# Six paired blocks instead of five in a down projection, with VectorE's work reordered

### What does this kernel compute?

```python
# one layer, x is (1, 2048, 1024) float32, d_ff = 2816
z = rms_norm(x, g_pre) @ w_in                 # q, k, v, u, v'
mix = concat(rms_norm(attention(q, k, v)), rms_norm(spatial_gating(u, v'))) @ w_out
x = x + rms_norm(mix, g_mix_post)
h = rms_norm(x, g_ffn_pre)
f = (silu(h @ w_gate) * (h @ w_up)) @ w_down  # w_down is 2816 x 1024
return x + rms_norm(f, g_ffn_post)
```

### What does the change do?

- Six pairs in place of five. The pieces are reordered: chunks 20 and 21, which stood last and plain, become a pair, and the pairs begin at positions 3, 5, 8, 11, 14 and 17 instead of 3, 6, 9, 12 and 16. Three plain pieces instead of four are left for behind the last pair.
- The third batch of activation sums has two pairs instead of one. Its first block is written by ScalarE when group 10 is turned (`copy_turned(10)`); TensorE's first pair waits for that copy as well.
- VectorE's list in the down projection follows the new order, with one more TD1 to TD4 and `TD_low`. `pair_sums_first(1)`, `turned_again(5)` and `pair_sums_second(1)` come before `act_lo(NG - 1)`. `split_lo(DN0 + 8)`, made ahead of `TD1(2)` before, comes behind `TD4(2)`. `mix4` moves behind the addition of M3.
- Earlier in the kernel, on VectorE, `tile_sum` moves ahead of `act_lo(0)`, and `T4(0)` and `T_low(0, "M6")` ahead of `act_lo(2)`. After the first residual, the squares of token tile 0 (`x1_squares(0)`) and one more weight split come before the transposed activations are read.

ScalarE's list in the down projection is reordered in the same way (left out here).

```diff
@@ -47,11 +47,11 @@
 DN0 = FF0 + NG * WIDE_PIECES
 NPIECES = DN0 + KF
 
-DN_SPLIT = KF - 4
-DN_CHUNK = (0, 1, 2, 12, 13, 3, 14, 15, 4, 16, 17, 5, 18, 19, 6, 7, 10, 11, 8, 9, 20, 21)
-PAIRED = (3, 6, 9, 12, 16)
-LAST_PLAIN = 15
-BATCH = (2, 2, 1)
+DN_SPLIT = KF - 3
+DN_CHUNK = (0, 1, 2, 12, 13, 14, 15, 3, 16, 17, 4, 18, 19, 5, 20, 21, 6, 10, 11, 7, 8, 9)
+PAIRED = (3, 5, 8, 11, 14, 17)
+LAST_PLAIN = 16
+BATCH = (2, 2, 2)
 PM_ORDER = ("M1", "M2", "M6", "M5", "M7", "M3", "M4")
 
 
@@ -551,7 +551,10 @@
 
             def mix_squares(t, a):
                 e.wait_ge(mm_done, 2 * t + a + 1)
-                e.wait_ge(ssm_done if t or a else ssB_done, 2 * t + a or TILES)
+                if t and a == 0:
+                    e.wait_ge(ssy_done, t)
+                else:
+                    e.wait_ge(ssm_done if t or a else ssB_done, 2 * t + a or TILES)
                 e.activation(squares[:, 0:HALF], MIX[t][:, a, :], ACT.Square, scale=D ** -0.5,
                              accum_out=ssm[:, 2 * t + a:2 * t + a + 1]).then_inc(ssm_done, 1)
 
@@ -565,7 +568,7 @@
 
             def x1_squares(t):
                 e.wait_ge(x1_done, 2 * t + 2)
-                e.wait_ge(ssy_done if t else ssm_done, t or 2 * TILES)
+                e.wait_ge(ssm_done, 2 * t + 2)
                 e.activation(squares[:, :], xtok[t][:, :], ACT.Square, scale=D ** -0.5,
                              accum_out=ssy[:, t:t + 1]).then_inc(ssy_done, 1)
 
@@ -662,13 +665,14 @@
             for t in range(TILES):
                 mix_squares(t, 0)
                 mix_squares(t, 1)
-                split_hi(FF1 + t)
+                split_hi(FF1 + 2 * t)
+                if t == 0:
+                    split_hi(FF1 + 1)
+                    x1_squares(0)
                 h2_hi(t, 0)
                 h2_hi(t, 1)
-            split_hi(FF1 + 2)
-            x1_squares(0)
+            split_hi(FF1 + 3)
             x1_squares(1)
-            split_hi(FF1 + 3)
             silu(0, 0)
             silu(0, 1)
             for p in range(FF0 + 8, FF0 + 16):
...
@@ -916,7 +923,7 @@
 
             def pair_sums_first(b):
                 a11, a21, a12, a22 = turned_blocks(b)
-                e.wait_ge(turned_copied, (2, 4, 4)[b])
+                e.wait_ge(turned_copied, (2, 4, 5)[b])
                 if b == 2:
                     e.wait_ge(turned_summed, 1)
                 pair_sum_of(b, 0, a21, a22, ALU.add)
@@ -1220,10 +1227,11 @@
                 mix_gained(t, 1)
                 x1(t, 0)
                 x1(t, 1)
-                split_lo(FF1 + t)
+                split_lo(FF1 + 2 * t)
+                if t == 0:
+                    split_lo(FF1 + 1)
                 h2_lo(t, 0)
                 h2_lo(t, 1)
-            split_lo(FF1 + 2)
             split_lo(FF1 + 3)
             gated(0, 0)
             gated(0, 1)
@@ -1233,10 +1241,10 @@
             gated(1, 1)
             for p in range(FF0 + 15, FF0 + 20):
                 split_lo(p)
+            for i in range(4):
+                tile_sum(i)
             act_lo(0)
             act_lo(1)
-            for i in range(4):
-                tile_sum(i)
             split_lo(FF0 + 20)
             gated(2, 0)
             gated(2, 1)
@@ -1257,10 +1265,10 @@
             form_lo(3)
             split_lo(SP0)
             T3(0)
+            T4(0)
+            T_low(0, "M6")
             act_lo(2)
             act_lo(3)
-            T4(0)
-            T_low(0, "M6")
             split_lo(SP0 + 1)
             T_low(0, "M5")
             gated(4, 0)
@@ -1323,60 +1331,66 @@
             split_lo(DN0 + 3)
             split_lo(DN0 + 4)
             TD_low(0)
-            split_lo(DN0 + 5)
             TD1(1)
             TD3(1)
             TD2(1)
             TD4(1)
+            split_lo(DN0 + 5)
             split_lo(DN0 + 6)
-            split_lo(DN0 + 7)
             act_lo(8)
             act_lo(9)
             gated(10, 0)
             gated(10, 1)
             TD_low(1)
+            pair_sums_first(1)
+            turned_again(5)
+            pair_sums_second(1)
             act_lo(NG - 1)
-            pair_sums_first(1)
-            pair_sums_second(1)
-            split_lo(DN0 + 8)
+            split_lo(DN0 + 7)
             pair_low(1)
-            turned_again(5)
             pair_sums_first(2)
             pair_sums_second(2)
             TD1(2)
             TD3(2)
             TD2(2)
             TD4(2)
+            split_lo(DN0 + 8)
             split_lo(DN0 + 9)
+            TD_low(2)
             split_lo(DN0 + 10)
-            TD_low(2)
-            pair_low(2)
-            split_lo(DN0 + 11)
             TD1(3)
             TD3(3)
             TD2(3)
             TD4(3)
+            split_lo(DN0 + 11)
             split_lo(DN0 + 12)
+            TD_low(3)
+            pair_low(2)
             split_lo(DN0 + 13)
-            TD_low(3)
-            split_lo(DN0 + 14)
             TD1(4)
             TD3(4)
             TD2(4)
             TD4(4)
+            split_lo(DN0 + 14)
             split_lo(DN0 + 15)
+            TD_low(4)
+            TD1(5)
+            TD3(5)
+            TD2(5)
+            TD4(5)
             split_lo(DN0 + 16)
             split_lo(DN0 + 17)
-            TD_low(4)
-            for d in range(18, KF):
+            split_lo(DN0 + 18)
+            TD_low(5)
+            for d in range(19, KF):
                 split_lo(DN0 + d)
             mix(PM_BANK["M2"], PM_BANK["M2"], mix1, 2, 0)
             mix(mix2[:, :], PM_BANK["M6"], mix1, 3, 0)
             mix(mix3[:, :], PM_BANK["M5"], mix2, 4, 2)
-            mix(mix4[:, :], PM_BANK["M7"], mix2, 5, 2)
             mix(PM_BANK["M3"], PM_BANK["M3"], mix3, 6, 3)
-            mix(PM_BANK["M4"], PM_BANK["M4"], mix4, 7, 4)
-            mix(mix5[:, :], PM_BANK["M5"], mix4, 7, 4)
+            mix(mix4[:, :], PM_BANK["M7"], mix2, 6, 2)
+            mix(PM_BANK["M4"], PM_BANK["M4"], mix4, 7, 5)
+            mix(mix5[:, :], PM_BANK["M5"], mix4, 7, 5)
             mix(V56[:, 1, :], V56[:, 1, :], mix5, 7, 7)
             for t in range(TILES):
                 out_gained(t, 0)
@@ -1654,6 +1668,7 @@
                             e.wait_ge(act_done, 2 * NG)
                     elif m == "M5" and j == 0:
                         e.wait_ge(aT_split, NG)
+                        e.wait_ge(turned_copied, 5)
                     if m in ("M1", "M2", "M4"):
                         cc, tok = (c if m == "M1" else c + 1), chunk(1 if m == "M4" else 0)
                         a_hi, a_lo = actT_hi[:, cc, tok], actT_lo[:, cc, tok]
@@ -1772,7 +1787,7 @@
                     turn_act(NG - 1)
             for t in range(TILES):
                 for a in range(2):
-                    e.wait_ge(mixed, (1, 5, 6, 8)[2 * t + a])
+                    e.wait_ge(mixed, (1, 4, 6, 8)[2 * t + a])
                     for d in range(DN_SPLIT, KF):
                         ins = down(d, t, a)
                     ins.then_inc(dn_done, 1)
```

More of the change, by code:

```diff
@@ L745, in _ @@
             split_hi(DN0 + 6)
-            split_hi(DN0 + 7)
             copy_turned(8)
@@ L753, in _ @@
             TD_high(1)
-            split_hi(DN0 + 8)
+            split_hi(DN0 + 7)
+            copy_turned(10)
             act_hi(NG - 1)
             pair_high(1)
+            split_hi(DN0 + 8)
             split_hi(DN0 + 9)
-            split_hi(DN0 + 10)
             TD_high(2)
             pair_high(2)
+            split_hi(DN0 + 10)
             split_hi(DN0 + 11)
             split_hi(DN0 + 12)
+            TD_high(3)
             split_hi(DN0 + 13)
-            TD_high(3)
             split_hi(DN0 + 14)
             split_hi(DN0 + 15)
+            TD_high(4)
             split_hi(DN0 + 16)
             split_hi(DN0 + 17)
-            TD_high(4)
-            for d in range(18, KF):
+            split_hi(DN0 + 18)
+            TD_high(5)
+            for d in range(19, KF):
                 split_hi(DN0 + d)
```

### What does the profiler show before the change?

The page is one execution under the profiler, slowest core; times in us unless marked ns, Lnnn a source line. Parts: engine busy times, 40 slices in busy tenths (PEclk is TensorE's granted clock), DMA queues, the critical chain, the costliest instruction groups (busy, mean ns, idle before and its releaser), DMA issues.

```text
span 270.8 us, 3678 instructions; the slowest of 8 cores (270.0 to 270.8 us)
## 1 busy us (share of the span) xinstructions
PE 261.4 (97%) x1349; PEld 217.9 (80%) x1349; DVE 227.6 (84%) x318; ACT 163.7 (60%) x271; POOL 18.1 (7%) x41
## 2 busy tenths in 40 slices
PE   7799999999999999999999999999999999999990
PEld 7698878888888888888888888888888888888880
DVE  2697988798995869979979998999899689999743
ACT  5785469878736797574473486566567426774121
POOL 2002000223041110000000000000000000000020
PEclk9999999999999999999999999999999999999998
DMA  6998999971536487566555666745645566610022
GB/s 162 307 336 276 339 324 321 312 227 63 175 108 211 139 272 240 177 179 212 165 190 188 174 224 224 232 157 160 227 157 180 206 181 188 206 49 0 2 79 77
DMA packets 15746, 51.79 MB, mean 191 GB/s; under 512 B 2160, under 2 KB 2288, under 8 KB 15728
## 3 DMA queue, kind: packets, MB, share of 16 engines
q1 hardware_dynamic: 15568, 51.29, 58.6%
q10 hardware_dynamic: 160, 0.26, 0.3%
HBM read 50.50 MB, written 1.05 MB: 190 GB/s over the span
## 4 chain that ended last, share of the span: by engine, by line
PE 91%; DMA 3%; issue 2%; ACT 1%; POOL 1%; SPq 0%; DVEq 0%; DVE 0%; POOLq 0%
PE S L1391 11%; PE S L1393 11%; PE S L1392 11%; PE VT L1391 10%; PE VT L1393 10%; PE VT L1392 10%; PE Z L1393 6%; PE Z L1391 6%; PE Z L1392 6%; DMA w_raw<-kv_weights 3%; PE KH L1623 1%; PE VT L1623 1%; PE VT L1486 1%; PE KH L1393 1%; PE KH L1391 1%
## 5 line engine op out<-in xcount | busy, mean ns | idle before, releaser
L827 DVE TENSOR_TENSOR w_lo<-w_raw,w_hi 128x1024 fp32r<-128x1024 f32 x77 | 91.1, 1217 | 4.1 <-ACT w_hi L475 4.1
L475 ACT ACTIVATE w_hi<-w_raw 128x1024 fp32r<-128x1024 f32 x77 | 78.2, 1057 | 27.0 <-DVE w_raw L952 15.5
L1391 PE MATMUL S<-w_hi,h2T_hi 128*128 128x512 f32 x84 | 33.3, 396 | 0.0
L1393 PE MATMUL S<-w_hi,h2T_lo 128*128 128x512 f32 x84 | 32.8, 391 | 0.0
L1392 PE MATMUL S<-w_lo,h2T_hi 128*128 128x512 f32 x84 | 32.7, 390 | 0.0
L1391 PE MATMUL VT<-w_hi,h2T_hi 128*128 128x512 f32 x68 | 26.5, 389 | 0.0
L1392 PE MATMUL VT<-w_lo,h2T_hi 128*128 128x512 f32 x68 | 26.5, 389 | 0.0
L1393 PE MATMUL VT<-w_hi,h2T_lo 128*128 128x512 f32 x68 | 26.5, 389 | 0.0
L1391 PEld LDWEIGHTS S<-w_hi,h2T_hi 128*128 128x128 f32 x84 | 15.8, 188 | 3.6 <-issue 0.3
L1393 PEld LDWEIGHTS S<-w_hi,h2T_lo 128*128 128x128 f32 x84 | 15.8, 188 | 3.3
L1392 PEld LDWEIGHTS S<-w_lo,h2T_hi 128*128 128x128 f32 x84 | 15.8, 188 | 3.1
(11 more groups left out here) (325 smaller groups left out, 602.6 us busy)
## 6 DMA issues: line engine op xcount, KB each, us to landing
w_raw<-weights SPq DMA_DIRECT2D x86, 512.0 KB, 4.5
w_raw<-kv_weights SPq DMA_DIRECT2D x4, 256.0 KB, 7.6
xtok<-x_tok SPq DMA_DIRECT2D x2, 512.0 KB, 16.9
xrest<-x_rest SPq DMA_DIRECT2D x3, 320.0 KB, 7.8
postm<-post_mix SPq DMA_DIRECT2D x1, 512.0 KB, 15.4
postf<-post_ffn SPq DMA_DIRECT2D x1, 512.0 KB, 18.3
out<-y SPq DMA_DIRECT2D x2, 256.0 KB, 2.2
xfirst<-x_first SPq DMA_DIRECT2D x1, 332.0 KB, 2.8
```

Source lines behind the costliest of these rows:

```text
L475: ins = e.activation(w_hi[s][:, :], w_raw[s][:, :], ACT.Copy)
L827: e.tensor_tensor(w_lo[s][:, :], w_raw[s][:, :], w_hi[s][:, :].bitcast(F32), ALU.subtract).then_inc(w_split, 1)
L1391: e.matmul(out_ap, lhi, rhi, start=start, stop=False, skip_group_check=onto)
L1393: return e.matmul(out_ap, llo, rhi, start=False, stop=stop, skip_group_check=onto)
```

### How fast was the old version?

| what | value |
|---|---|
| time, median of 3 | 273.01 us (272.96 to 273.04) |
| profiled execution | 272.59 us, span 270.8 us on its slowest core |
| spans of the 8 cores | 270.0 to 270.8 us, granted clock 0.993 to 0.997 |
| TensorE matmul busy | 261.4 us (97% of the span), 1349 instructions |
| VectorE busy | 227.6 us (84%), 318 instructions |
| ScalarE busy | 163.7 us (60%), 271 instructions |
| GpSimd busy | 18.1 us (7%) |
| HBM read | 50.50 MB |

### What was expected?

TensorE was taken to bound this stage; some 1.1 us of its waiting for VectorE less 0.68 us saved gave +0.4 us, so 273.4 us, with a range of 272.4 to 274.0 us.

### What happened to the run time?

Run time stayed within half a per cent, up by 0.32%.

With the change the kernel took 273.95 us (median; 273.65 to 275.01) against 273.04 us before in the same comparisons. The ratio of the two is 1.0032 (95% interval 1.0018 to 1.0046): slower by about 0.9 us. The profiled execution took 274.2 us, with a span of 272.4 us on its slowest core, core 3, at a granted clock of 0.997; the spans of the eight cores were 270.7 to 272.4 us.

What follows compares the result with a forecast made beforehand.

Steps and rivals of the forecast that it cites:

- What TensorE saves: In the down projection, one more pair removes three matmuls at 0.227 us each, 0.68 us off the path setting the end.
- The gate and the list: TD1 of the third pair waits for TensorE's first pair (221.14, before and after); behind it VectorE gets 6.1 us more.
- The waits up to the first addition: TensorE waits some 1.1 us in all, at the plain piece before the last pair and for VectorE's first addition.
- The step that failed: Behind the first addition, the 36 matmuls of the last three plain pieces follow unhindered.
- The moves ahead of the down projection: Earlier in the kernel, the moves touch VectorE and ScalarE work behind which TensorE is packed; they were given nothing.

### Why was the prediction right in its direction and half the size?

The prediction was 273.4 us, +0.4 us, with a range of 272.4 to 274.0 us. The kernel took 273.95 us against 273.04 us, 1.0032 of before (1.0018 to 1.0046). That is inside the range, but only 0.05 us below its upper end, and it is slower by over 0.2%, to which a chance of 0.35 had been given; "within 0.2%" had been held likelier (0.43).

The main cause: VectorE's list behind `TD1(2)` grew by about 6.1 us (the first addition came 5.61 us later, and 0.56 us of idle time ahead of it was used up) and became longer than TensorE's work over the same stretch, so TensorE waited four times, 1.41 us in all, which is more than the 0.68 us that the sixth pair saves. With one weight split of 1.14 us moved out of that list into VectorE's idle time ahead of `TD1(2)`, and all of TensorE's work unchanged, the kernel took 272.56 us, 0.9986 of before (0.9975 to 0.9998), and the stretch from the transposes of the last activations to the last matmul fell from 51.98 to 50.67 us; before the change it was 51.25 us. With most of the sixth pair's weight sums and their splits left out of VectorE's list instead, it was 50.91 us.

Point by point:

- **What TensorE saves.** Three matmuls at 0.227 us, 0.68 us, was right. With the split moved, the stretch is 0.58 us shorter than before the change. The 0.10 us that is left lies in the last pieces: on five of the eight cores most of it is one step of 0.28 to 0.31 us at the start of the second result bank, on the others it is spread over steps of 0.23 to 0.25 us.
- **The gate and the list.** That `TD1(2)` cannot start before TensorE has finished its first pair, so that added work behind it cannot be made early, was right: it started 8.22 us behind those transposes in both kernels, although VectorE was idle for 2.04 us ahead of it after the change. The list from there to the first addition was put at 34.8 us (221.14 to about 255.9) and measured 34.78 us (222.04 to 256.82).
- **The waits up to the first addition.** Put at 1.1 us; measured 0.34 + 0.45 + 0.33 = 1.12 us. The prediction named two of the three places, the split of the plain piece ahead of the last pair and the first addition; it missed the wait for the low part of the fifth pair's weight sums (0.34 us). That did not change the sum, because TensorE could not start the last pieces before the first addition in any case, and what it had waited earlier it did not wait there.
- **The step that failed.** The prediction let the 36 matmuls of the last three pieces follow unhindered. But only the first result bank starts on the first addition; the second one needs the fourth. Before the change the second bank had much room, although it needed five additions: the first bank took 12 matmuls, 2.72 us, and the additions began 3.2 us ahead of it. After, the first bank takes 9 matmuls, 2.04 us, and the additions begin 0.74 us ahead of it. On the profiled core the fourth ended at 259.70 and the second bank began at 259.76. From the first matmul of these pieces to the last it took 8.22 us instead of 7.93, so 0.29 us was lost: some 0.13 in the first bank, which started slowly behind its wait, and the rest at the second. With the first addition alone pulled ahead of a split, the first bank began 0.33 us sooner and the last matmul came at the same time, 51.97 to 52.03 us behind the transposes, where it was 51.95 to 52.02: the fourth addition took it all back.
- **The moves ahead of the down projection.** Given nothing, rightly: alone they made 0.9998 of before (0.9989 to 1.0007).
- **What is left.** The stretch accounts for +0.73 us, within 0.04 us on every core, and the medians differ by 0.91 us. The rest, under 0.2 us, lies within the interval (+0.5 to +1.3 us); the cores started their matmuls at 15.6 to 17.8 us in the profiled executions of all these kernels, and that spread is larger than the rest. The kernel with only the first addition pulled ahead has the same stretch, and took 273.6 us against 272.92 us before, +0.7, but that is a single execution. So it stays open whether the rest is a cost of the change.

### What carries over to other kernels?

Where two engines are both near full, price a saving on one by the list of the other, counted from the last point at which that list is held (here a buffer that comes free when a pair is done): the added work that can't be moved ahead of that point comes out as waiting once the slack there (0.56 us here) is used up, whatever the busy share over the whole kernel says. Walk through every wait that follows, not only the first: shortening the last stage takes away the time in which later additions were hidden. And look for idle time ahead of the gate first; one split moved there turned a loss of 0.3% into a gain of 0.1%. The change had itself taken a split out of that time: the one of piece 8 stood ahead of `TD1(2)` before and behind `TD4(2)` after, and VectorE's idle time ahead of `TD1(2)` went from 0.72 to 2.04 us.

### What did the hardware show beyond that?

In these traces a wait of TensorE costs more than the time until its operand is there. The second matmul behind each of the four waits starts 0.33 to 0.34 us after the first (245.76 to 246.09, 249.62 to 249.95, 257.57 to 257.91, 259.76 to 260.10) instead of 0.23 us, at a granted clock of 1.00. So the second result bank, whose first matmul came only 0.02 us late on this core (0.25 us behind the last one of the first bank, at 259.51), still lost over 0.1 us. What makes the second step longer no run here shows.
